# Feed-forward, down projection and last gate with weights unsplit in fp32, products of even and odd k tiles in the two column halves of the array

**Trace summary.** One profiled execution on the slowest core, in us unless ns is written; L12 is line 12 of the kernel. 1 busy time (PEld: TensorE's weight loads), 2 busy tenths in 40 slices (PEclk: granted clock), 3 DMA queues, 4 the chain that ended last, 5 costly groups with the idle time before them and its releaser, 6 DMA issues.

```text
span 603.0 us, 7123 instructions; the slowest of 8 cores (589.1 to 603.0 us)
## 1 busy us (share of the span) xinstructions
PE 529.1 (88%) x2531; PEld 409.1 (68%) x2531; DVE 474.8 (79%) x897; ACT 313.6 (52%) x479; POOL 159.6 (26%) x135
## 2 busy tenths in 40 slices
PE   4528979999999998999999999668669799998986
PEld 4526656668768874555688898454368698997845
DVE  0797796579749976689278778998957889999976
ACT  3236155443314327576147454277647867774844
POOL 0090000000000345269971028453710000000071
PEclk9999999998799996599999999797759899886886
DMA  8969470212121221000332028609332989994700
GB/s 236 294 211 282 142 245 0 71 70 71 70 71 60 99 87 71 0 1 1 140 136 74 27 84 268 270 6 339 170 141 73 337 293 342 303 321 155 279 1 17
DMA packets 12211, 88.28 MB, mean 146 GB/s; under 512 B 1472, under 2 KB 2384, under 8 KB 4752
## 3 DMA queue, kind: packets, MB, share of 16 engines
q1 hardware_dynamic: 11616, 86.09, 41.6%
q0 software_dynamic: 560, 1.74, 1.2%
HBM read 87.56 MB, written 0.26 MB: 146 GB/s over the span
## 4 chain that ended last, share of the span: by engine, by line
PE 59%; DVE 28%; DMA 7%; ACT 2%; issue 2%; SPq 1%; DVEq 0%; ACTq 0%
PE ps L1254 11%; PE ps L1256 10%; PE ps L1255 10%; DMA raw<-in_stream_dram 7%; DVE A L2301 4%; PE ps L1459 3%; DVE Ar L2248 3%; DVE A L1924 3%; PE ps L1770 3%; PE ps L1771 3%; PE ps L1486 2%; PE ps L1485 2%; DVE A L2405 2%; PE ps L1451 2%; DVE lot L2248 1%
## 5 line engine op out<-in xcount | busy, mean ns | idle before, releaser
L1254 PE MATMUL ps<-Bh,whi 128*128 128x512 f32 (+2 forms) x208 | 88.5, 425 | 0.0
L1256 PE MATMUL ps<-Bh,wlo 128*128 128x512 f32 (+2 forms) x208 | 83.1, 400 | 0.0
L1255 PE MATMUL ps<-Bl,whi 128*128 128x512 f32 (+2 forms) x208 | 82.9, 399 | 0.0
L786 ACT ACTIVATE whi<-raw 128x2048 fp32r<-128x2048 f32 (+2 forms) x19 | 34.1, 1792 | 47.3 <-DMA raw<-in_stream_dram 47.3
L1254 PEld LDWEIGHTS ps<-Bh,whi 128*128 128x128 f32 (+2 forms) x208 | 39.7, 191 | 13.9 <-issue 5.3
L1255 PEld LDWEIGHTS ps<-Bl,whi 128*128 128x128 f32 (+2 forms) x208 | 39.7, 191 | 9.4 <-issue 1.9
L1256 PEld LDWEIGHTS ps<-Bh,wlo 128*128 128x128 f32 (+2 forms) x208 | 39.4, 189 | 9.5 <-issue 0.4
L643 POOL COPY A<-A 128x1 f32<-128x1 f32 x4 | 2.7, 666 | 160.0 <-ACT A L906 142.8
L1872 DVE TENSOR_TENSOR wlo<-raw,whi 128x2048 fp32r<-128x2048 f32 (+2 forms) x18 | 38.3, 2126 | 2.1 <-ACT whi L786 2.1
L2301 DVE SCALAR_TENSOR_TENSOR A<-A,vec 128x66 f32<-128x66 f32 x108 | 38.9, 425 | 0.0
L756 POOL TENSOR_TENSOR Ar<-A,hit 128x2048 fp32r<-128x2048 f32 (+1 forms) x2 | 7.9, 3945 | 105.0 <-ACT hit L1001 105.0
(11 more groups left out here) (399 smaller groups left out, 1520.4 us busy)
## 6 DMA issues: line engine op xcount, KB each, us to landing
raw<-in_stream_dram SPq DMA_DIRECT2D x31, 1024.0 KB, 6.4
A<-in_stream_dram SPq DMA_DIRECT2D x6, 2048.0 KB, 9.9
Rf<-in_stream_dram SPq DMA_DIRECT2D x4, 2048.0 KB, 10.0
Bhf<-in_stream_dram SPq DMA_DIRECT2D x3, 2048.0 KB, 11.1
Blf<-in_stream_dram SPq DMA_DIRECT2D x3, 2048.0 KB, 10.3
A<-in_gate_dram SPq DMA_DIRECT2D x4, 1024.0 KB, 13.0
rawt<-in_stream_dram SPq DMA_DIRECT2D x2, 2048.0 KB, 10.1
R<-in_xT_dram SPq DMA_DIRECT2D x4, 512.0 KB, 8.4
```

The source lines that it names most:

```text
L786: f(whi[:, w % HIS, 0:k * nn], raw[:, ci % RAWS, 0:k * nn], ACT.Copy).then_inc(s_hi, 1)
L1254: mm(dst, wh, xh, start=start, stop=False)
L1255: mm(dst, wh, xl, start=False, stop=False)
L1256: return mm(dst, wl, xh, start=False, stop=stop)
```

**Old kernel.**

- time, median of 3 runs: 604.21 us (600.55 to 606.26)
- profiled execution, slowest core: span 603.0 us (cores 589.1 to 603.0)
- PE busy / PE weight load busy: 88% / 68%
- DVE busy / ScalarE busy / GpSimd busy: 79% / 52% / 26%
- granted TensorE clock, core 3: 0.899
- the chain that ended last: PE 59%, DVE 28%, DMA 7%
- gate and up groups: about 472 to 550 us
- down: about 551 to 576 us
- norm, last gate, output: about 576 to 603 us

**Reference program.**

```python
def conv_gated_ffn(xn, w_gate, w_up, dw_w, dw_b, w_down):       # D_MODEL 1024, D_FF 2816
    g = causal_depthwise_conv(xn @ w_gate, dw_w, dw_b)          # width 3, so the gate needs the halo
    return (jax.nn.gelu(g, approximate=True) * (xn @ w_up)) @ w_down
...
    for i in range(DEPTH):
        mix = hybrid_mixer(...)
        h = h + rms_norm_2(mix, g_mix_post[i])
        ffn = conv_gated_ffn(rms_norm_2(h, g_ffn_pre[i]), w_ffn_gate[i], w_ffn_up[i],
                             ffn_dw_w[i], ffn_dw_b[i], w_ffn_down[i])
        h = h + rms_norm_2(ffn, g_ffn_post[i])
        e = rms_norm_2(p[i] @ w_ple_proj[i], g_ple[i])
        h = h + jax.nn.sigmoid(h @ w_ple_gate[i]) * e
```

**Patch.** Weights and activations of this part are no longer split. A product is one plain fp32 matmul on the landed tile. For the 64 own tokens, even k tiles are multiplied in columns 0 to 63 of the array and odd ones in 64 to 127, so a PSUM bank holds two partial sums in its two partition halves; gate and up now share one product of 512 columns. For the 32 halo tokens, which only the gate needs, k tiles go round the four 32-column quarters. The partial sums are added in the turning, by fp32 products with stacked identity matrices (`twice`, `fourfold`), or, for down and the last gate, by the addition of the two halves that was there before. Nine landing places take the tiles in place of six; the copies of ScalarE and the subtractions of DVE and GpSimd for the tail are gone.

```diff
-        tail_raw = [Rf[:, :], Bhf[:, :], Blf[:, :], A[:, 6 * T:14 * T], rawt[:, :], A[:, 22 * T:30 * T]]
-        tail_lo = [Rr[:, :], Br[0], Br[1], Ar[:, 6 * T:14 * T], lot[:, :], Ar[:, 22 * T:30 * T]]
-        tail_hi = [Ar[:, 36 * T:44 * T], hit[:, 0, :], hit[:, 1, :]]
+        tail_raw = [Rf[:, :], Bhf[:, :], Blf[:, :], A[:, 6 * T:14 * T], A[:, 36 * T:44 * T], rawt[:, 1, :],
+                    rawt[:, 0, :], rawt[:, 2, :], A[:, 22 * T:30 * T]]
...
-            for i in range(2, len(tails)):
-                tail_low(i)
...
-                f(gate[c % 2], ps[0:C, 3 * (c % 2), 0:256], ACT.Copy, scale=rst(3)).then_inc(s_gu, 1)
-                f(up[c % 2], ps[:, 1 + c % 2, 0:256], ACT.Copy, scale=rst_up).then_inc(s_gu, 1)
-                thi()
+                f(gown[c % 2], ps[:, 3 * (c % 2), :], ACT.Copy, scale=rst_own).then_inc(s_gu, 1)
+                f(ghalo[c % 2], ps[:, 1 + c % 2, 0:256], ACT.Copy, scale=rst_halo).then_inc(s_gu, 1)
...
-            def both_parts(dst, stat, wts, first, last):
-                wh, wl = wts
-                mm(dst, stat, wh, start=first, stop=False)
-                return mm(dst, stat, wl, start=False, stop=last)
+            def in_halves(at_bank, columns, stat, k, wt, count):
+                half = slice(OWN * (k % 2), OWN * (k % 2) + OWN)
+                return mm(ps[half, at_bank, columns], stat[:, k, 0:OWN], wt, start=k < 2, stop=k >= count - 2,
+                          skip_group_check=True)
+
+            def in_quarters(at_bank, columns, stat, k, wt, count):
+                quarter = slice(H * (k % 4), H * (k % 4) + H)
+                return mm(ps[quarter, at_bank, columns], stat[:, k, OWN:C], wt, start=k < 4, stop=k >= count - 4,
+                          skip_group_check=True)
...
-                    nc.tensor.transpose(dst[:, n * C + H:(n + 1) * C], gate[c % 2][0:OWN, block],
-                                        ident[0:OWN, 0:OWN])
-                    nc.tensor.transpose(dst[:, n * C:n * C + H], gate[c % 2][OWN:C, block], ident[OWN:C, OWN:C])
-                for n in range(2):
-                    ins = mm(dst[:, 2 * C + n * OWN:2 * C + (n + 1) * OWN], up[c % 2][:, n * P:(n + 1) * P], twice,
-                             start=True, stop=True)
+                    mm(dst[:, n * C:n * C + H], ghalo[c % 2][:, block], fourfold, start=True, stop=True)
+                    mm(dst[:, n * C + H:(n + 1) * C], gown[c % 2][:, block], twice, start=True, stop=True)
+                    ins = mm(dst[:, 2 * C + n * OWN:2 * C + (n + 1) * OWN],
+                             gown[c % 2][:, 256 + n * P:256 + (n + 1) * P], twice, start=True, stop=True)
...
-                    by_token(ps[0:C, 3 * (c % 2), 0:256], [h2[k]], [tuple(x[:, 0:256] for x in wts[k])], [0],
-                             k == 0, k == KD - 1)
-                    ins = both_parts(ps[:, 1 + c % 2, 0:256], h2own[k], [x[:, 256:512] for x in wts[k]], k == 0,
-                                     k == KD - 1)
+                    in_halves(3 * (c % 2), slice(0, 512), h2f, k, wts[k], KD)
+                for k in range(KD):
+                    ins = in_quarters(1 + c % 2, slice(0, 256), h2f, k, wts[k][:, 0:256], KD)
...
-                for k in range(len(wts)):
-                    pe.wait_ge(s_fl, (k0 + k) // 2 + 1)
+                for k in range(0, len(wts), 2):
+                    pe.wait_ge(s_fd, (k0 + k) // 2 + 1)
                     for i in range(2):
-                        ins = both_parts(ps[:, 4 + i, :], fp[:, k0 + k, :], [x[:, 512 * i:512 * i + 512] for x in wts[k]],
-                                         k0 + k == 0, k0 + k == NJ - 1)
+                        for kk in (k, k + 1):
+                            ins = in_halves(4 + i, slice(0, 512), ff, k0 + kk, wts[kk][:, 512 * i:512 * i + 512], NJ)
...
-                for half, part in shares(i)[0]:
-                    dve.wait_ge(s_thi, 2 * i + half + 1)
-                    v.tensor_tensor(tail_lo[i % TRAWS][:, part], tail_raw[i % TRAWS][:, part],
-                                    tail_hi[i % THIS][:, part].bitcast(F32), ALU.subtract).then_inc(s_tlo, 1)
```

More of the change, by code:

```diff
@@ L54 @@
 U0, GP0, Q0, K0, V0, GA0, QI0, KI0, WI0, E1 = 0, 512, 1024, 1536, 1664, 1792, 2304, 2816, 2880, 2888
-C_ID, C_R64, C_R32, C_HS, C_ONE, C_FREQ, C_RC, C_FROW, C_TWO, C_TRI, C_COS, C_SIN, C_END = (
-    0, 128, 256, 384, 386, 388, 389, 405, 421, 485, 613, 1125, 1637)
+C_ID, C_R64, C_R32, C_HS, C_ONE, C_FREQ, C_RC, C_FROW, C_TWO, C_FOUR, C_TRI, C_COS, C_SIN, C_END = (
+    0, 128, 256, 384, 386, 388, 389, 405, 421, 485, 517, 645, 1157, 1669)
 W_SEL, W_OK, W_IN = 0, NCORES, NCORES + 1
@@ L137, in constants @@
     c[:, C_TWO:C_TWO + OWN] = np.tile(np.eye(OWN), (2, 1))
+    c[:, C_FOUR:C_FOUR + H] = np.tile(np.eye(H), (4, 1))
     c[:, C_RC:C_RC + 16] = 1.0 / np.arange(1, 17)
@@ L169, in build @@
         Rpad, r_at = place("R", [P, KD, H + T])
-        Rr, _ = place("Rr", [P, 4096], F32R, r_at)
         Rf, _ = place("Rf", [P, 4096], F32, r_at)
-        rawt, _ = place("rawt", [P, 4096], F32, raw_at)
-        lot, _ = place("lot", [P, 4096], F32R, raw_at)
-        hit, _ = place("hit", [P, 2, 4096], F32R, raw_at + 4 * 4096)
+        rawt, _ = place("rawt", [P, 3, 4096], F32, raw_at)
         R = Rpad[:, :, H:H + T]
@@ L291, in build @@
         gffnpost = by_tok(15, D)
[L293 to L298, removed]
+        h2f, h3f, ff = at_tile(3, 8, C), at_tile(3, 8, OWN), at_tile(30, NJ, OWN)
+        gown = [A[:, i * T:i * T + T] for i in (19, 20)]
+        ghalo = [A[:, 21 * T + 256 * i:21 * T + 256 * i + 256] for i in range(2)]
         otok, lows = A[0:OWN, 0:D], A[0:OWN, 19 * T:19 * T + D]
-        twice = con[:, C_TWO:C_TWO + OWN]
+        twice, fourfold = con[:, C_TWO:C_TWO + OWN], con[:, C_FOUR:C_FOUR + H]
         htok, hn = M[0:C, 0:D], M[0:C, D:2 * D]
@@ L311, in cg @@
             return at_tile(14.5 + 0.25 * (c % 2), 2, OWN)
-        def fc(c):
-            return at_tile(14 + 0.25 * (c % 2), 2, OWN)
         posw, angw, turnw, tmpw, sinw, cosw = (tok[0:C, 0:1], *(tok[0:C, 16 * i:16 * i + 16] for i in range(1, 6)))
         ssw, mxw, nbw, smw, rsmw = (tok[0:C, 96 + 12 * i:108 + 12 * i] for i in range(5))
-        rst_up = tok[:, 9:10]
+        rst_own, rst_halo = tok[:, 9:10], tok[:, 14:15]
         def rst(i):
@@ L346, in mid_places @@
                     (r0, h1), ((M[:, 0:2048], Mr[:, 0:2048]), a_pair(26)[1]), (r2, h0), (r1, h2_)]
-        tail_raw = [Rf[:, :], Bhf[:, :], Blf[:, :], A[:, 6 * T:14 * T], rawt[:, :], A[:, 22 * T:30 * T]]
-        tail_lo = [Rr[:, :], Br[0], Br[1], Ar[:, 6 * T:14 * T], lot[:, :], Ar[:, 22 * T:30 * T]]
-        tail_hi = [Ar[:, 36 * T:44 * T], hit[:, 0, :], hit[:, 1, :]]
[L351 to L371, removed]
+        tail_raw = [Rf[:, :], Bhf[:, :], Blf[:, :], A[:, 6 * T:14 * T], A[:, 36 * T:44 * T], rawt[:, 1, :],
+                    rawt[:, 0, :], rawt[:, 2, :], A[:, 22 * T:30 * T]]
+        TRAWS = len(tail_raw)
         chunks, mids, tails, at = [], [], [], 0
@@ L405, in build @@
         PTBANK, OBANK, GUTBANK = (7, 0), (1, 2), (6, 7)
-        TAIL_RAW_FREE = ["kva1", "kr", "e1", None, "mix3", "mix3"]
-        TAIL_HI_FREE = [None, "mix2", "mix3"]
+        TAIL_RAW_FREE = ["kva1", "kr", "e1", None, None, "mix2", "mix3", "mix3", "mix3"]
         MID_DVE = [0, 1, 2, 3]
@@ L476, in build @@
         s_ang, s_tab = sem("s_ang"), sem("s_tab")
-        s_fill, s_midhi, s_midlo, s_midlop, s_tlop = (sem("s_fill"), sem("s_midhi"), sem("s_midlo"), sem("s_midlop"), sem("s_tlop"))
+        s_fill, s_midhi, s_midlo, s_midlop = sem("s_fill"), sem("s_midhi"), sem("s_midlo"), sem("s_midlop")
         s_win, s_pw, s_mask, s_gmix, s_gpre = (sem("s_win"), sem("s_pw"), sem("s_mask"), sem("s_gmix"), sem("s_gpre"))
-        s_gfp, s_gple, s_thi, s_tlo, s_wsel = (sem("s_gfp"), sem("s_gple"), sem("s_thi"), sem("s_tlo"), sem("s_wsel"))
+        s_gfp, s_gple, s_wsel = sem("s_gfp"), sem("s_gple"), sem("s_wsel")
         s_wg, s_wh, s_wl, s_rB, s_kva = (sem("s_wg"), sem("s_wh"), sem("s_wl"), sem("s_rB"), sem("s_kva"))
@@ L488, in build @@
         s_lnx, s_lnsq, s_lnv, s_lnr, s_lnc = (sem("s_lnx"), sem("s_lnsq"), sem("s_lnv"), sem("s_lnr"), sem("s_lnc"))
[L489 to L492, removed]
+        s_silu, s_h2, s_hn, s_h2f = sem("s_silu"), sem("s_h2"), sem("s_hn"), sem("s_h2f")
+        s_gu, s_z, s_gl, s_fd = sem("s_gu"), sem("s_z"), sem("s_gl"), sem("s_fd")
+        s_plo, s_psum, s_en, s_pTh = sem("s_plo"), sem("s_psum"), sem("s_en"), sem("s_pTh")
+        s_pTl, s_h3, s_h3f, s_sgo = sem("s_pTl"), sem("s_h3"), sem("s_h3f"), sem("s_sgo")
         s_ot = sem("s_ot")
@@ L589, in tail_land @@
             def tail_land(i):
-                if i == 3:
+                if i in (3, 4):
                     sp.wait_ge(s_qk2, 8)
@@ L604, in _ @@
             mid_land(6, len(mids))
-            for i in (1, 2, 3):
+            for i in (1, 2, 3, 4):
                 tail_land(i)
@@ L609, in _ @@
```

(152 more changed lines are left out.)

**Forecast.** The prediction took PE alone to bound the gate and up stage after the change. Groups at +8 or -3 us, with 8 us given back and down and last gate unchanged, gave 604 or 593 us; it took 600, range 584 to 622.

**Effect.** Change in run time: -4.1%.

The changed kernel took 583.56 us, median of 4 runs, beside 602.38 us for the kernel before in the same session. Two of its four executions were disturbed, so the comparison rests on the ratio of the others: 0.9585, 95% interval 0.9512 to 0.9659, that is 604.21 x 0.9585 = 579 us, 25 us less. The profiled execution took 574.2 us against 603.0. The forecast was 600 us, range 584 to 622.

What follows compares the result with a forecast made beforehand.

Steps and rivals of the forecast that it cites:

- With the subtractions gone, PE bounds the groups alone: Gate and up stage: without DVE's subtractions, 4.4 us of every 6.7 us period, PE would be the only bound.
- The price of a group, 7.4 us if two column parts overlap and 6.4 us if quarters overlap four deep, against 6.7 before: Gate and up groups: products plus about 1.6 us of turning set the period; over eleven groups +8 or -3 us.
- the cheaper case: Gate and up groups: quarters overlap four deep, 10,240 columns in 4.8 us, period 6.4 us, -3 us over eleven groups.
- Products in different column parts overlap: Gate and up stage: PE loses little or nothing only if products in different column parts run beside each other.
- full queueing: Products of the two halves queue: groups +71 us, down and last gate double, about 700 us; chance about one in eight.
- Down and last gate keep their columns, so no change: Down and last gate, 24 and 9 us: columns stay the same when pairs overlap, so no change was counted.
- What is given back around the stage, 8 us: Around the gate and up stage: a 2.6 us wait, 4.1 us of slow DVE operations and about 1 us of subtractions saved.
- The 4.1 us of DVE beside GpSimd: Two DVE operations take 2.84 and 2.71 us instead of 0.74 and 0.68 beside GpSimd; 4.1 us given back.
- the wait of 2.6 us for a split: Start of the gate and up stage: the one wait for a split goes away, 2.6 us given back.
- The about 1 us for the subtractions behind the last transposes: After the last transposes: the subtractions there go away, about 1 us given back.
- DMA is no limit: Tile loads: nine landing places run ahead of a 7 us period; a 2 MB tile takes 6.7 us at 312 GB/s.

**Why the prediction was wrong.**

**The main cause of the gain** is that DVE no longer subtracts high parts from the weights. Before, two subtractions of 2.24 us each stood in every 6.7 us period of the gate and up groups and between the tiles of down, and the chain of waits ran through them. With the old split products kept and only the subtractions for the weights left out, GpSimd's among them (the high part used twice), the kernel took 583.6 us, ratio to the kernel before 0.966, and the period fell from 6.72 to 6.08 us; the changed kernel has 0.9585 and 6.07 us. With subtractions of the same size put back into the changed kernel, it took 598.3 us, ratio 0.988, so they take back 18 of the 25 us. The forecast was 600 us in the range 584 to 622; the ratio gives 579 us, and the plain median 583.6 also lies just under the range. The direction was right, the size was not: 4 us against 25.

**With the subtractions gone, PE bounds the groups alone:** right. After the change the chain of the groups is PE's work alone, 6.07 us in each period.

**The price of a group, 7.4 us if two column parts overlap and 6.4 us if quarters overlap four deep, against 6.7 before:** this term was mis-sized, and it is the first step that failed. The forecast took the halves at 3.8 us and measured 3.58; the quarters at 1.9 us two deep or 1.0 four deep, measured 1.00; the turning at about 1.6 us, measured 1.49. So the cheaper case was the true one, and even it was 0.3 us too dear. A forecast of 600 us with 8 us given back puts +4 us on the groups; the nine periods from the first group's turning to the tenth's gave 5.2 us instead (59.8 to 54.6 us).

**Products in different column parts overlap:** right, and this is what the change depends on. With all own products in one half the kernel took 640.9 us, and 16 records 7.01 us instead of 3.58. That run queued the halves alone. Had the quarters queued too, at the same price per column, each group would have taken 2.5 us more, so full queueing is worth about 668 us by this estimate; the prediction's 700 us for it was some 30 us too dear. The Trainium skill, "TensorEngine Tiling (Array Packing)", Key Properties, says that tiles of the array operate independently and may execute matmuls in parallel; by that rule, the traces agree for halves (3.58 against 7.01 us), and for quarters by estimate (1.00 against 3.5 us).

**"Down and last gate keep their columns, so no change":** the second step that failed. Down fell from 24.7 to 19.0 us. Columns were only the bound of PE. Down also had two subtractions per tile on DVE, about 4.5 us, for 3.5 us of PE's work. On core 0 of the kernel before, with a mean clock of 0.99 over most of down, the chain ran through DVE until 4.4 us ahead of down's end; with subtractions put back into the changed kernel down took 27.0 us instead of 19.0. On the slowest core before the clock was the bound instead: PE worked through down without a gap at a mean clock of 0.76 (0.50 up to about 555.5 us, then 0.81) and needed 24.7 us, while DVE was busy 22.5 of them. The form of the products is the smallest part: with the old products at a clock of 1.00 and no subtractions down took 20.1 us.

**What is given back around the stage, 8 us:** too small. The 4.1 us of DVE beside GpSimd were exact, and the wait of 2.6 us for a split went too. The whole stretch from the first turning of the normalised rows to down fell by 14.5 us, of which the nine periods are 5.2. Of the rest, 6.7 us lie ahead of them: the first product stood 1.15 us behind that turning, where the activations were split, and stands 0.55 us behind it now; from there to the second group it took 8.85 us with the wait of 2.6 in it, against 4.58 now; and the second group's products took 6.42 us against 4.58. In each of these two groups the granted clock was at 0.50, the lower level, for about 3 us, and it isn't now. The last 2.6 us lie ahead of down: the last group's turning waited 1.7 us on this core (2.8 on six others) for a multiplication of DVE that stood behind one more tile's two subtractions, 4.48 us on the chain. The about 1 us for the subtractions behind the last transposes can't be told apart: the last gate with the output fell by 2.1 us in all, with a clock of 0.88 in place of 0.67.

**DMA is no limit:** right. With six landing places in place of nine the kernel took 580.3 us, ratio 0.956, and PE had no gaps in the groups.

**The clock** was taken as it was. Before, cores 2 and 3 stood at 0.81 in down and in the late groups while cores 0, 5 and 7 had 1.00 in most of the same stretch, and every core fell to 0.50 for some us around the start of down, where PE had waited for DVE; after, all eight cores have 1.00 in groups and down. On the slowest core before, core 3, PE was busy without a gap from 513 to 545 us at 0.81, with 6.8 us a period, so there the clock alone would have kept the pace down too; but core 6, with 1.00 in the same groups and a period of 6.7 us, took 602.5 us, nearly the slowest core's 603.0. The new form of the products isn't what raises it: the old products without the subtractions also ran at 1.00 in the groups on seven of eight cores, and at 0.98 on the eighth, which had 0.92 in down. The high part stood in for the low one there, so the data differ. The new products with DVE's work put back came down to 0.93 to 0.98 in the groups. What the 0.81 of two cores of one die hangs on isn't settled here; nor is it shown that PE's waits cause the stretches at 0.50: a core had one in down of the old kernel without subtractions, where PE had no gap. The cores that had a clock of 0.95 in the groups before still gained, by 18 to 30 us each: the median core went from 595 to 571 us.

**What to carry to other kernels.**

When a helper engine and TensorE both look full, ask for the period of each alone: leaving the helper's work out of the old kernel, its result unused, prices the relief in one run, before any new form of the products is written. Count the helper's work in every stage that it serves, also where the columns of TensorE stay the same. Where narrow fp32 products are spread over column parts of the array, interleave the parts: the advantage is that neighbours run at once. For halves it was a factor of 2 when they alternated and 1.3 when eight records of one half came before eight of the other; for quarters it is about 3.5 by estimate.

**What the runs showed of the hardware.**

- At a granted clock of 1.00, sixteen fp32 records (two for each product) of 128x64 by 512 columns take 7.01 us in one half of the array and 3.58 us alternating between two. Sixteen of 128x32 by 256 columns take 1.00 us over four quarters; at the same price per column in one part they would take 16 x 0.22 = 3.5 us, an estimate.
- The parts needn't strictly alternate. With eight records for the even half and then eight for the odd one the sixteen took 5.35 us, 12 steps instead of 16, and 88 records in such blocks took 21.25 us against 19.03 alternating and 37.91 in one half. The quarters in the order 0, 0, 1, 1, 2, 2, 3, 3 took 1.02 us against 1.00. This fits a PE that runs about four records ahead in each part; that depth is inferred from these three numbers.
- The Trainium skill, "TensorE: Matmul & The Clock Gate", Part 3, says that matmuls start and end strictly in program order. If the odd half could start only with the last even record, the 16 would need 15 steps, 6.6 us; the run measured 5.35, so here the measurement decides.
- A DVE operation of 64x512 on two SBUF operands took 0.7 us alone and 2.7 to 2.8 us while GpSimd worked on a subtraction; with all subtractions for the weights left out of the old kernel, it took 0.7 us at the same place.
